# Hybrid attention block on eight cores: chunk slots by pairs, an early slot in the gates' memory, halves at two inputs, norm rows loaded one by one

## The chip, the cores and the metric

One Trainium2 chip, eight cores. Every core runs the same program on its own 64 of the 512 tokens, with all tokens before them recomputed where they are needed; no core talks to another. The time is device microseconds of the slowest core. A core has a matrix engine (TensorE, in the rows PE for matmuls and PEld for weight loads), VectorE (DVE), ScalarE (ACT), GpSimd (POOL), SyncE (SP, which here issues every transfer) and 16 DMA engines.

## The reference, cut to what matters

```
for l in range(DEPTH):                                   # one layer, d_model 1024, 16 + 512 tokens
    u = rms_norm(h, norm_mix_pre[l]) @ w_in[l]
    u_sb, u_rw, gate_sb, gate_rw = jnp.split(u, cut, axis=-1)
    sq, sk, sv = jnp.split(u_sb, 3, axis=-1)
    o_sb = stick_breaking_attention(sq, sk, sv)          # 8 heads of 64
    u_rw = token_shift(u_rw, rw_shift_mu[l])
    rr, rk, rv, rxw, rxa, rxg = jnp.split(u_rw, rw_cut, axis=-1)
    o_rw = rwkv7_time_mix(rr, rk, rv, rxw, rxa, rxg, ...)  # 8 heads of 64, a scan over the tokens
    merged = (jax.nn.sigmoid(gate_sb) * (o_sb @ w_branch_sb[l])
              + jax.nn.sigmoid(gate_rw) * (o_rw @ w_branch_rw[l]))
    h = h + rms_norm(merged @ w_out[l], norm_mix_post[l])
    f = rms_norm(h, norm_ffn_pre[l])
    f = (jax.nn.silu(f @ w_ffn_gate[l]) * (f @ w_ffn_up[l])) @ w_ffn_down[l]   # d_ff 2816
    h = h + rms_norm(f, norm_ffn_post[l])
```

## The kernel before

All numbers are fp32, and a core's program is written out by hand: each engine has its own list, semaphores join them, and nothing is scheduled by a tool. `ORDER_PE`, `ORDER_ACT`, `ORDER_DVE` and `ORDER_POOL` give the order of the middle stage.

The first stage (to about 140 us) computes keys, values and the like for all tokens: 17 weight units of 512 KB, each split into a high and a low part and used in three products on the matrix engine (line 1161). The middle stage (to about 279 us) runs attention and the scan over nine chunks of 64 tokens with many small matmuls (line 1254). The scan's operands lie in `at`, `bt`, `kt`, `vv`, four tiles of 4 pairs of heads x 9 chunks x 64 columns; `ab_t` and `kv_t` (`abkv`) are views that take two of these tiles as one of 8 pairs. Between them stand the large matmuls of the core's own tokens (`own_unit`, line 1232): gate units g0 to g15, then four branch units of attention (`b0` to `b3`) in the middle stage. The tail then has four branch units of the scan, eight of the output matrix, 48 of the gate and up matrices of the ffn and 22 of its down matrix.

Each of these units uses one load. There are 111 loads, numbered as they are used: 0 to 8 are the core's own query and scan inputs, 9 to 24 the gate units (load 16 is g7, 17 is g8, 21 is g12), 25 to 32 the branches, 33 to 40 the output matrix, 41 to 88 gate and up of the ffn, 89 to 110 its down matrix. SP issues them in this order (`load_own`, line 530). A load goes into a slot of memory of 4 KB in each partition, and SP waits until what was in the slot is done with. Slots come from a ring that grows: 16 in the first stage's memory, four more from load 25 on (attention's keys, chunk 1), eleven from load 29 on (sums, chunk 3, attention), four from load 50 on (chunks 4 to 7, one slot in each of the four tiles, free with chunk 7's product `Z`). Two of the first 16 are lent: they are used once, and then hold the norm rows (`gain`, `gain_last`) and the residual. `own_used` counts the units that are done, `own_landed` tells when a load has landed. Loads from 9 to 56 also wait until the load three places before them has landed (`IN_FLIGHT`, `PACED`).

The tail's vectors are 128 x 512: the two halves of the 1024 columns stand on the two halves of the partitions. DVE multiplies the branches by the gates (`m0`, `m1`) and adds them (`merged`), the matrix engine turns the sum in four pieces, ACT copies it (`mgT`), and the eight output units use it; the same happens ahead of the ffn (`f_in`, `fT`). `keep_on` puts idle matmuls in between. A wait that matters here: ahead of its tail DVE waits until `tail_in` says that all four rows (two gains, the residual, the last gain) have landed.

Of the kernel before, what the change touches and what calls it, by code (L numbers as in the profile page):

```python
# [8 lines left out]
ALU = mybir.AluOpType  # L9
# [94 lines left out]
IN_FLIGHT, PACED = 3, W_FFN + 2 * KT  # L104
KEYS_AT, MORE_AT, LAST_FROM, GAINS_AT = 25, 29, 50, 48

# [52 lines left out]
WARM = 128  # L159
KEEP = (6, 3, 3, 11, 5, 3)  # L160

# [10 lines left out]
def build(nc, xt_in, w_a, w_own, w_ffn2, w_down, decay_up, aaa_up, gate_up, vecs, gains, x_own, kf, kb, out):  # L172
    with ExitStack() as ctx:
# [33 lines left out]
        h_own_at = cursor[0]  # L207
        h_own = sb("h_own", [P, KT, OWN + 1])
        gate_t = [sb(f"gate_{n}", [P, 512]) for n in ("sb", "rw")]
        qT = sb("qT", [P, PAIRS, OWN])  # L210
# [128 lines left out]
        for i in sorted(range(SPL), key=lambda i: (i - N_IN) % SPL):  # L339
# [3 lines left out]
        early_slots = RAW + SPL  # L343
        ring += slots_in(f"used{N_IN - 1}", free_a + 4096 * (RAW + 2 * SPL), free_a + 4096 * late_slots)


# [140 lines left out]
        def cur(k):  # L487
# [4 lines left out]

        TAIL_ACT = ["mgT", "out_sq", "out_root", "fT", "f_sq", "f_root", "root_set", "down_sq", "down_root"]
        TAIL_DVE = ["gains", "x_gain", "m0", "m1", "merged", "out_both", "out_rec", "f_in", "out_gain", "out_res", "f_rec",
                    "down_gain", "down_rec", "down_res"]
        TAIL_PE = ["mrg_tp", "out_sum", "f_tp", "f_sum", "down_sum"]

        @block.sync
        def _(sp):
            def load_unit(u):  # L500
                if u >= RAW:
                    sp.wait_ge(w_split, u - RAW + 1)
                sp.dma_start(raw3(u), w_a[u]).then_inc(w_in_raw[u % RAW], 16)

            def load_own(n):
                since = ring[slot_of[n]][0]
                if before[n]:
                    sp.wait_ge(own_used, before[n][-1] + 1)
                elif since.startswith("split"):
                    sp.wait_ge(w_split, int(since[5:]) + 1)  # L510
                elif since.startswith("used"):
# [12 lines left out]
                if n < W_FFN + 4 * KT:  # L524
                    src = w_own[n]
                elif n < W_DOWN:
                    src = w_ffn2[n - W_FFN - 4 * KT]
# [136 lines left out]
        def _(act):  # L664
# [174 lines left out]

            act.wait_ge(tail_pe, TAIL_PE.index("mrg_tp") + 1)  # L840
            s_.activation(mgT[:].rearrange("p c h n -> p (c h n)"), bank(7), ACT.Copy).then_inc(tail_act, 1)
            act.wait_ge(own_used, W_FFN)
            norm_root("out", bank(6))
            act.wait_ge(tail_pe, TAIL_PE.index("f_tp") + 1)
            s_.activation(fT[:].rearrange("p c h n -> p (c h n)"), bank(5), ACT.Copy).then_inc(tail_act, 1)
            act.wait_ge(tail_dve, TAIL_DVE.index("out_res") + 1)
# [17 lines left out]
        def _(dve):  # L864
# [260 lines left out]
            root_of("out", 2)  # L1125
            v_.scalar_tensor_tensor(ztok[:], ztok[:], small[:, 2:3], x_gain[:], ALU.mult, ALU.add).then_inc(tail_dve, 1)
            dve.wait_ge(tail_dve, TAIL_DVE.index("f_in") + 1)
            v_.scalar_tensor_tensor(mrg[1][:], bank(6), small[:, 2:3], gain[:, 0, :], ALU.mult, ALU.mult).then_inc(tail_dve, 1)
# [21 lines left out]
        def _(pe):  # L1150
# [370 lines left out]
            def fold_sum(what):  # L1521
                pe.wait_ge(tail_act, TAIL_ACT.index(f"{what}_sq") + 1)
                t_.matmul(bank(7, 1), fold, small[:, 0:1], start=True, stop=True).then_inc(tail_pe, 1)

            keep_on(KEEP[0])
            pe.wait_ge(tail_dve, TAIL_DVE.index("merged") + 1)
# [6 lines left out]
            fold_sum("out")  # L1533
            keep_on(KEEP[4])
            pe.wait_ge(tail_dve, TAIL_DVE.index("f_in") + 1)
            turn(ztok, 5, 4).then_inc(tail_pe, 1)
            keep_on(KEEP[5])
            pe.wait_ge(tail_act, TAIL_ACT.index("fT") + 1)

# [10 lines left out]
            for q, w in enumerate(FQ):  # L1550
                for m in range(2):
                    for k in range(KT):
                        own_unit(W_FFN + (2 * q + m) * KT + k, 3 * m + q, fT[:, k % 4, k // 4, :], k == 0, k == KT - 1)
                        if q == 0 and m == 0 and k == 3:
                            fold_sum("f")
# [86 lines left out]
```

## Time and profile before

| what | us |
|---|---|
| median of three runs | 375.23 |
| the three runs | 367.69, 375.23, 375.71 |
| the profiled execution | 369.31 |
| its span on the slowest core | 367.5 |
| spans of the eight cores | 357.1 to 367.5 |
| PE busy, share of the span | 323.0 (88%) |
| DVE busy, share | 194.4 (53%) |
| ACT busy, share | 129.7 (35%) |
| DMA engines, share of the span on the data queue | 61.3% |

The profile is one execution on the chip, and shows the slowest core. A view by stretches gives, for each stretch of time, every engine's busy time (with its instructions), the granted share of the matrix engine's clock, the busy share of the 16 DMA engines and GB/s. The chain of waits follows the work that ended last backwards, each step to what released it. A matmul's end is modelled, so a busy matrix engine is not one at its peak.

### The profile page before, as it was taken

How to read it: one execution, taken by the hardware profiler on the slowest of the kernel's cores; microseconds unless marked ns; L12 is line 12 of the kernel's file. 1: busy time of each engine (PE TensorE's matmuls, PEld its weight loads, DVE VectorE, ACT ScalarE, POOL GpSimd, SP SyncE). 2: the span in 40 equal slices, each digit the busy share in tenths (PEclk: the TensorE clock that was granted, in tenths of full speed). 3: DMA queues.
4: the chain of work that ended last, by engine and by line, in shares of the span. 5: the costliest groups of instructions: out<-in, count | busy, mean ns of one | idle time of the engine just before them, and what ended most of it. 6: DMA issues, size and time to landing. Idle time of an engine off the chain costs nothing.

```text
span 367.5 us, 10182 instructions; the slowest of 8 cores (357.1 to 367.5 us)
## 1 busy us (share of the span) xinstructions
PE 323.0 (88%) x4546; PEld 231.0 (63%) x4546; DVE 194.4 (53%) x318; ACT 129.7 (35%) x204; POOL 57.3 (16%) x74
## 2 busy tenths in 40 slices
PE   6799999999999967987779888779598999999973
PEld 6699999999999854467665654556264453334210
DVE  1989587979797662463879724557244031001001
ACT  3934175666647241141871502323040130101021
POOL 0031414152535621000210101110000000000000
PEclk9899999999999998996969989999699999999998
DMA  7993312221313478892430288945889999999991
GB/s 173 300 290 120 116 60 78 81 71 61 114 63 103 124 185 282 270 268 91 137 98 4 92 227 284 310 129 189 274 246 303 324 297 319 323 302 301 306 351 47
DMA packets 35963, 70.88 MB, mean 193 GB/s; under 512 B 3536, under 2 KB 20048, under 8 KB 35920
## 3 DMA queue, kind: packets, MB, share of 16 engines
q1 hardware_dynamic: 35920, 70.24, 61.3%
q8 instruction: 36, 0.59, 0.7%
q14 instruction: 7, 0.06, 0.1%
HBM read 69.96 MB, written 0.26 MB: 191 GB/s over the span
## 4 chain that ended last, share of the span: by engine, by line
PE 79%; issue 8%; DMA 6%; DVE 3%; ACT 2%; POOL 0%; SPq 0%; DVEq 0%; POOLq 0%; ACTq 0%
PE psum L1161 26%; PE psum L1232 21%; PE psum L1254 16%; DMA own_w_used<-in_w_down 4%; PE psum L1381 2%; DMA w_raw<-in_w_a 2%; PE psum L1441 2%; DVE h_lo L882 1%; PE psum L1215 1%; PE psum L1452 1%; PE psum L1206 1%; PE psum L1384 1%; PE psum L1239 1%; PE psum L1478 1%; PE psum L1289 1%
## 5 line engine op out<-in xcount | busy, mean ns | idle before, releaser
L1161 PE MATMUL psum<-h_hi,w_hi 128*128 128x264 f32 x272 | 58.4, 296 | 5.3 <-DVE h_lo L882 4.6
L1161 PE MATMUL psum<-h_lo,w_hi 128*128 128x264 f32 x272 | 55.9, 287 | 0.0
L1161 PE MATMUL psum<-h_hi,w_lo 128*128 128x264 f32 x272 | 55.8, 287 | 0.0
L1161 PEld LDWEIGHTS psum<-h_hi,w_hi 128*128 128x128 f32 x272 | 43.0, 191 | 8.8 <-DVE w_lo L869 3.9
L1161 PEld LDWEIGHTS psum<-h_lo,w_hi 128*128 128x128 f32 x272 | 42.7, 190 | 0.0
L1161 PEld LDWEIGHTS psum<-h_hi,w_lo 128*128 128x128 f32 x272 | 42.6, 190 | 0.0
L749 ACT ACTIVATE w_inv<-psum 128x512 f32<-128x512 f32 (+1 forms) x25 | 13.9, 555 | 57.8 <-PE psum L1254 57.5
L869 DVE TENSOR_TENSOR w_lo<-w_raw,w_hi 128x1024 fp32r<-128x1024 f32 x17 | 23.2, 1365 | 17.8 <-ACT w_hi L671 17.7
L671 ACT ACTIVATE w_hi<-w_raw 128x1024 fp32r<-128x1024 f32 x17 | 17.9, 1055 | 32.6 <-PE psum L1161 26.8
L980 DVE COPY_PREDICATED x_inv<-byte_masks,psum 128x512 f32<-128x512 uint8 (+1 forms) x20 | 13.5, 674 | 28.1 <-PE psum L1254 28.1
L1254 PE MATMUL psum<-w_inv,xt 64*64 64x64 f32 x576 | 14.8, 234 | 10.2 <-issue 9.3
L985 DVE STREAM_TRANSPOSE xt<-x_inv 64x256 f32<-64x256 f32 (+1 forms) x50 | 20.6, 413 | 0.7
L1254 PEld LDWEIGHTS psum<-x_inv,aab 64*64 64x64 f32 x704 | 14.4, 146 | 9.2 <-issue 4.3
L1254 PEld LDWEIGHTS psum<-w_inv,xt 64*64 64x64 f32 x576 | 11.4, 142 | 12.5 <-issue 7.1
L1254 PE MATMUL psum<-x_inv,aab 64*64 64x64 f32 x704 | 17.7, 236 | 0.2 <-DVE x_inv L980 0.2
L857 ACT ACTIVATE act_t<-psum 128x512 f32<-128x512 f32 (+1 forms) x3 | 1.7, 562 | 45.2 <-PE psum L1239 45.2
L1232 PE MATMUL psum<-own_w_used,f_t 128*64 128x512 f32 (+1 forms) x68 | 14.0, 544 | 0.0
L927 DVE RECIPROCAL rnorm<-ksq 128x528 f32<-128x528 f32 x4 | 13.8, 3453 | 0.1
L1145 DVE TENSOR_TENSOR z_tok<-psum,gain_last 128x512 f32<-128x512 f32 x1 | 0.7, 692 | 24.9 <-ACT squares L836 24.9
L1232 PE MATMUL psum<-own_w_used,h_own 128*64 128x512 f32 x48 | 13.6, 673 | 0.0
L655 POOL TENSOR_TENSOR b_t<-b_t,p_chunk 128x256 f32<-128x256 f32 x8 | 5.0, 621 | 50.8 <-PE psum L1254 50.6
L1136 DVE SCALAR_TENSOR_TENSOR ffn_act<-psum,small,ffn_sig 128x512 f32<-128x512 f32 (+1 forms) x3 | 2.1, 706 | 17.8 <-ACT ffn_sig L854 17.8
(309 smaller groups left out, 608.8 us busy)
## 6 DMA issues: line engine op xcount, KB each, us to landing
own_w_used<-in_w_own SPq DMA_DIRECT2D x27, 512.0 KB, 5.9
w_raw<-in_w_a SPq DMA_DIRECT2D x17, 512.0 KB, 4.2
own_w_split<-in_w_own SPq DMA_DIRECT2D x12, 512.0 KB, 3.9
own_w_attention<-in_w_own SPq DMA_DIRECT2D x12, 512.0 KB, 7.4
own_w_used<-in_w_down SPq DMA_DIRECT2D x7, 512.0 KB, 14.0
own_w_sums<-in_w_own SPq DMA_DIRECT2D x6, 512.0 KB, 6.6
own_w_used<-in_w_ffn SPq DMA_DIRECT2D x8, 384.0 KB, 9.0
own_w_attention<-in_w_down SPq DMA_DIRECT2D x6, 512.0 KB, 9.9
```

The lines of the kernel that those rows point to most:

```text
L655: g.tensor_tensor(t, t, pcb, ALU.mult).then_inc(mix_pool, 1)
L671: s_.activation(w_hi[u % SPL][:], raw[u % RAW][:], ACT.Copy).then_inc(w_hi_done, 1)
L749: s_.activation(ww[:, :, 0:m, :], sides(IB, 0, m), ACT.Copy).then_inc(mix_act, 1)
L869: v_.tensor_sub(w_lo[u % SPL][:], raw[u % RAW][:], w_hi[u % SPL][:].bitcast(F32)).then_inc(w_split, 1)
L927: v_.reciprocal(rnorm[:], ksq[:]).then_inc(prep_dve, 1)
L980: v_.copy_predicated((x_t if j == LAST else xx)[:, :, 0:m, :], mask, sides(IB, 256, m)).then_inc(mix_dve, 1)
L985: ins = v_.transpose(side_of(x_t, head(hd), 1, m), side_of(xx, head(1 - hd), 1, m))
L1161: mm = t_.matmul(o, w[:, k * P:(k + 1) * P], xs[:, k, c0:c1], start=(k == 0 and i == 0), stop=(k == KT - 1 and i == 2))
L1232: mm = t_.matmul(psum[64 * h:64 * h + 64, b, 0:w].rearrange("p (a n) -> p a n", a=parts(n)), lhs, in_slot(n)[:, h], start=first, stop=last)
L1254: mm = t_.matmul(psum[rows(p, hd, moved), bnk + p // 2, o0:o0 + n], w(k, p), m(k, p), start=first, stop=last, skip_group_check=True)
L1381: t_.matmul(psum[64 * i:64 * i + 64, 4, :], h_own[:, n, 1 - i:OWN + 1 - i], w[:, 0:512], start=(n == 0), stop=(n == KT - 1))
L1441: mm = t_.matmul(o, kT[:, p, k0:k0 + P], q_two[:, p, :, :], start=True, stop=True, skip_group_check=True)
```

## The change

The sigmoids' memory `gate_t` (two tiles of 512 columns) becomes a slot for one load before the gates are computed; load 16 goes there, and SP issues it with unit 8 of the first stage. The slot is lent like the two under the norm rows, so the first ring has 17 slots, three of them lent, and the numbers from which the ring grows move by one. The four slots in chunks 4 to 7 are cut otherwise: two in chunks 4 and 5 and two in chunks 6 and 7, each over two tiles, free with chunk 5's and chunk 7's `Z`. The four norm rows are no longer issued together after load 48 but one each after loads 47, 51, 55 and 59, with the residual third. Ahead of the output matrix and of the ffn, sums, turns and copies work on 256 columns at a time, and the order in which the weights of these matrices are taken follows (`BY_SIDE`). There are fewer idle matmuls (`KEEP`).

```diff
-KEYS_AT, MORE_AT, LAST_FROM, GAINS_AT = 25, 29, 50, 48
+KEYS_AT, MORE_AT, LAST_FROM, GAINS_AT = 26, 30, 51, (47, 51, 55, 59)
-KEEP = (6, 3, 3, 11, 5, 3)
+KEEP = (3, 1, 3, 5, 1)
+SIDE = 256
+BY_SIDE = (0, 1, 4, 5, 2, 3, 6, 7)
...
+        ring += slots_in("unsigned", gate_at, gate_at + 4096)
+        lent = range(len(ring) - 3, len(ring))
+        assert len(ring) == W_GATE_RW
...
-            LAST_FROM: [(f"chunk{C1_4}", t[:, :, 4 * C:8 * C]) for t in (at, bt, kt, vv)],
+            LAST_FROM: [(f"chunk{c + 1}", t[:, :, c * C:(c + 2) * C]) for c in (4, 6) for t in abkv],
-        lent = (len(ring) - 2, len(ring) - 1)
...
-                if early_slots + IN_FLIGHT <= n < PACED:
+                if early_slots + IN_FLIGHT <= n < PACED and n != lent[-1]:
...
+                if u == 8:
+                    load_own(lent[-1])
...
-            for n in range(early_slots):
+            for n in (*range(lent[-1]), *range(lent[-1] + 1, N_OWN)):
                 load_own(n)
-            for n in range(early_slots, N_OWN):
-                load_own(n)
-                if n == GAINS_AT:
-
+                if n in GAINS_AT:
                     sp.wait_ge(own_used, lent_until)
-                    for dst, src in ((gain[:, 0, :], gains[0]), (gain[:, 1, :], gains[1]), (gain_last[:], gains[2]),
-                                     (resid[:], x_own)):
-                        sp.dma_start(dst, src).then_inc(tail_in, 16)
+                    dst, src = ((gain[:, 0, :], gains[0]), (gain[:, 1, :], gains[1]), (resid[:], x_own),
+                                (gain_last[:], gains[2]))[GAINS_AT.index(n)]
+                    sp.dma_start(dst, src).then_inc(tail_in, 16)
...
-            v_.tensor_mul(mrg[1][:], bank(1), gate_t[1][:]).then_inc(tail_dve, 1)
-            dve.wait_ge(tail_dve, TAIL_DVE.index("m1") + 1)
-            v_.tensor_add(mrg[0][:], mrg[0][:], mrg[1][:]).then_inc(tail_dve, 1)
+            for i in range(2):
+                c = slice(SIDE * i, SIDE * i + SIDE)
+                v_.tensor_mul(mrg[1][:, c], psum[:, 1, c], gate_t[1][:, c]).then_inc(tail_dve, 1)
+                dve.wait_ge(tail_dve, TAIL_DVE.index(("m1", "m1b")[i]) + 1)
+                v_.tensor_add(mrg[0][:, c], mrg[0][:, c], mrg[1][:, c]).then_inc(tail_dve, 1)
...
-            turn(mrg[0], 7, 4).then_inc(tail_pe, 1)
+            turn_side(mrg[0], 7, 0)
             keep_on(KEEP[1])
-            pe.wait_ge(tail_act, TAIL_ACT.index("mgT") + 1)
-            for k in range(KT):
-                own_unit(W_OUT + k, 6, mgT[:, k % 4, k // 4, :], k == 0, k == KT - 1)
+            pe.wait_ge(tail_dve, TAIL_DVE.index("merged1") + 1)
+            turn_side(mrg[0], 4, 1)
+            for j, k in enumerate(BY_SIDE):
+                if j % 4 == 0:
+                    pe.wait_ge(tail_act, TAIL_ACT.index(f"mgT{j // 4}") + 1)
+                own_unit(W_OUT + j, 6, mgT[:, k % 4, k // 4, :], j == 0, j == KT - 1)
...
```

The first place is SP's list of transfers around the norm rows, before. The names are slots: `own_w_split...` and `own_w_used...` lie in the first stage's memory, `a_t` to `v_t` are the chunk slots; the first two rows are loads 47 and 48.

```order
L530 DMA own_w_split150_172<-in_w_own 128x1024 [waits own_w_landed13,own_w_used]
L530 DMA own_w_split160_173<-in_w_own 128x1024 [waits own_w_landed0,own_w_used]
L555 DMA gain_rows_197<-in_gains 128x512 [waits own_w_used]
L555 DMA gain_rows_197<-in_gains 128x512
L555 DMA gain_last_198<-in_gains 128x512
L555 DMA resid_199<-in_x_own 128x512
L530 DMA own_w_used150_174<-in_w_own 128x1024 [waits own_w_landed1,own_w_used]
L530 DMA a_t_82<-in_w_own 128x4x256 [waits own_w_landed2,mix_pe]
L530 DMA b_t_83<-in_w_own 128x4x256 [waits own_w_landed3,mix_pe]
L530 DMA k_t_84<-in_w_own 128x4x256 [waits own_w_landed4,mix_pe]
L530 DMA v_t_85<-in_w_own 128x4x256 [waits own_w_landed31,mix_pe]
```

The same place after the change, from load 47 on:

```order
L542 DMA own_w_split140_171<-in_w_own 128x1024 [waits own_w_landed12,own_w_used]
L566 DMA gain_rows_198<-in_gains 128x512 [waits own_w_used]
L542 DMA own_w_split150_172<-in_w_own 128x1024 [waits own_w_landed13,own_w_used]
L542 DMA own_w_split160_173<-in_w_own 128x1024 [waits own_w_landed0,own_w_used]
L542 DMA own_w_used150_174<-in_w_own 128x1024 [waits own_w_landed1,own_w_used]
L542 DMA ab_t_86<-in_w_own 128x8x128 [waits own_w_landed2,mix_pe]
L566 DMA gain_rows_198<-in_gains 128x512 [waits own_w_used]
L542 DMA kv_t_87<-in_w_own 128x8x128 [waits own_w_landed3,mix_pe]
L542 DMA ab_t_86<-in_w_own 128x8x128 [waits own_w_landed4,mix_pe]
L542 DMA kv_t_87<-in_w_own 128x8x128 [waits own_w_landed32,mix_pe]
```

Three ordinary loads (48, 49, 50), each waiting for a unit's use, now stand between the first norm row and the first chunk slot, where one load (49) stood; the chunk slots have 8 pieces of 128 numbers in a partition, where they had 4 of 256.

The second place is DVE's list at the start of the tail, before: the products with the norm rows, then `m0`, `m1` and their sum.

```order
L1102 TENSOR_TENSOR y_own<-p_own,qT 128x256 [waits mix_dve]
L1106 TENSOR_TENSOR both_gains<-gain_rows 128x512 [waits tail_in]
L1107 TENSOR_TENSOR x_gain<-resid,gain_rows 128x512
L1110 TENSOR_TENSOR merge_157<-psum,gate_sb 128x512 [waits own_w_used,mix_act]
L1112 TENSOR_TENSOR merge_158<-psum,gate_rw 128x512 [waits own_w_used]
L1114 TENSOR_TENSOR merge_157<-merge_157,merge_158 128x512 [waits tail_dve]
```

And after:

```order
L1120 TENSOR_TENSOR y_own<-p_own,qT 128x256 [waits mix_dve]
L1124 TENSOR_TENSOR both_gains<-gain_rows 128x512 [waits tail_in]
L1125 TENSOR_TENSOR x_gain<-resid,gain_rows 128x512
L1128 TENSOR_TENSOR merge_157<-psum,gate_sb 128x512 [waits own_w_used,mix_act]
L1132 TENSOR_TENSOR merge_158<-psum,gate_rw 128x256 [waits own_w_used]
L1134 TENSOR_TENSOR merge_157<-merge_157,merge_158 128x256 [waits tail_dve]
L1132 TENSOR_TENSOR merge_158<-psum,gate_rw 128x256
L1134 TENSOR_TENSOR merge_157<-merge_157,merge_158 128x256 [waits tail_dve]
```

The second product and the sum are cut in two, side by side; the wait for the norm rows stands where it stood, ahead of them all.

## Rows read from the trace of the kernel before

**Rows 1.** Chain of waits, core 4: start us, us, what.
```profile
344.27 16.27 DMA own_w_used<-in_w_down
```
**Rows 2.** Timeline of the matrix engine, then busy times in the last stretch.
```profile
346.21 2.75 PE L1232 MATMUL psum<-own_w_attention,act_t 128*64 128x512 f32 x12
...
349.00:361.70 12.70, 9.11 (x35) 1.89 (x35) 0.00 (x0) 1.98 (x3) 0.00 (x0) 1.00 0.76 271
```
**Rows 3.** DMA queue of the data, 280 to 349 us: packets, MB, share of 16 engines.
```profile
q1 hardware_dynamic: 15106, 21.31, 99.3%
```
**Rows 4.** Stretches: us, busy PE, PEld, DVE, ACT, POOL, clock, DMA share, GB/s.
```profile
252.00:254.00 2.00, 1.93 (x48) 0.92 (x42) 1.61 (x5) 0.29 (x1) 0.00 (x0) 1.00 0.29 51
254.00:256.00 2.00, 2.00 (x106) 1.92 (x108) 1.05 (x3) 0.85 (x4) 0.00 (x0) 1.00 1.00 366
...
258.00:260.00 2.00, 0.00 (x0) 0.00 (x0) 0.00 (x0) 0.00 (x0) 0.00 (x0) 0.79 1.02 299
...
262.00:264.00 2.00, 2.00 (x50) 1.38 (x47) 1.08 (x3) 0.00 (x0) 0.00 (x0) 0.50 0.61 209
264.00:266.00 2.00, 2.00 (x8) 0.47 (x4) 1.04 (x4) 0.00 (x0) 0.00 (x0) 0.50 0.83 239
266.00:268.00 2.00, 1.93 (x68) 1.32 (x64) 0.00 (x0) 0.47 (x2) 0.00 (x0) 1.00 0.55 112
```
**Rows 5.** Chain of waits: gate units 8, 10 and 12, and what follows.
```profile
242.59 1.01 PE psum L1232 x4
...
249.88 1.01 PE psum L1232 x4
...
255.90 1.01 PE psum L1232 x4
...
257.29 4.43 issue
```
**Rows 6.** Timeline of SP: start us, us, engine, line, transfer, how many.
```profile
251.31 1.40 SPq L555 DMA_DIRECT2D gain_rows<-in_gains  x2
...
253.76 0.46 SPq L530 DMA_DIRECT2D own_w_used<-in_w_own  x1
254.66 0.55 SPq L530 DMA_DIRECT2D a_t<-in_w_own  x1
...
273.43 2.70 SPq L530 DMA_DIRECT2D own_w_scores<-in_w_own  x2
```
**Rows 7.** Spans and mean granted clock by core.
```profile
core 4: 367.5 us, clock 0.955
...
core 7: 363.0 us, clock 0.952
```
**Rows 8.** Chain of waits in 20 to 70 us, by line.
```profile
by line: PE psum L1161 89.8%; PE psum L1215 4.4%; PE psum L1206 3.6%; PE psum L1195 1.8%; issue 0.7%
```
**Rows 9.** Data queue in 184-186, 261-262, 315.3-319 and 22-23 us.
```profile
q1 hardware_dynamic: 1342, 0.68, 113.3%
...
q1 hardware_dynamic: 372, 0.39, 108.2%
...
q1 hardware_dynamic: 1365, 1.02, 101.0%
...
q1 hardware_dynamic: 624, 0.33, 122.5%
```
**Rows 10.** Instruction queue in 257 to 262 us: packets, MB, share.
```profile
q8 instruction: 1, 0.02, 2.5%
```
**Rows 11.** Timeline at the start of the tail.
```profile
278.60 0.42 DVE L1099 TENSOR_TENSOR p_own<-psum,p_own 128x256 f32<-128x256 f32 x1 [1.04 <-PE psum L1506]
...
279.40 0.68 DVE L1106 TENSOR_TENSOR both_gains<-gain_rows 128x512 f32<-128x512 f32 x1
...
283.24 0.69 DVE L1112 TENSOR_TENSOR merge<-psum,gate_rw 128x512 f32<-128x512 f32 x1 [1.95 <-PE psum L1232]
...
286.06 1.08 PE L1232 MATMUL psum<-kv_t,merged_t 128*64 128x512 f32 x4
```

More of the change, by code:

```diff
@@ L208, in build @@
         h_own = sb("h_own", [P, KT, OWN + 1])
+        gate_at = cursor[0]
         gate_t = [sb(f"gate_{n}", [P, 512]) for n in ("sb", "rw")]
@@ L490, in build @@
         rstd = small[0:OWN, 8:8 + HEADS]
-        TAIL_ACT = ["mgT", "out_sq", "out_root", "fT", "f_sq", "f_root", "root_set", "down_sq", "down_root"]
-        TAIL_DVE = ["gains", "x_gain", "m0", "m1", "merged", "out_both", "out_rec", "f_in", "out_gain", "out_res", "f_rec",
+        TAIL_ACT = ["mgT0", "mgT1", "out_sq", "out_root", "fT0", "fT1", "f_sq", "f_root", "root_set", "down_sq", "down_root"]
+        TAIL_DVE = ["gains", "x_gain", "m0", "m1", "merged0", "m1b", "merged1", "out_both", "out_rec", "f_in0", "f_in1", "out_gain", "out_res", "f_rec",
                     "down_gain", "down_rec", "down_res"]
-        TAIL_PE = ["mrg_tp", "out_sum", "f_tp", "f_sum", "down_sum"]
+        TAIL_PE = ["mrg_tp0", "mrg_tp1", "out_sum", "f_tp0", "f_tp1", "f_sum", "down_sum"]
         @block.sync
@@ L503, in load_unit, with by_side @@
                 sp.dma_start(raw3(u), w_a[u]).then_inc(w_in_raw[u % RAW], 16)
+            def by_side(n):
+                return n - (n - W_OUT) % KT + BY_SIDE[(n - W_OUT) % KT]
             def load_own(n):
@@ L510, in load_own @@
                     sp.wait_ge(w_split, int(since[5:]) + 1)
+                elif since == "unsigned":
+                    pass
                 elif since.startswith("used"):
@@ L520, in load_own @@
                     sp.wait_ge(mix_pe, upto(MIX_PE, "seq", int(since[5:]), "Z"))
-                if early_slots + IN_FLIGHT <= n < PACED:
+                if early_slots + IN_FLIGHT <= n < PACED and n != lent[-1]:
                     landed_in, at_ = own_landed(n - IN_FLIGHT)
                     sp.wait_ge(landed_in, at_)
-                if n < W_FFN + 4 * KT:
+                if n < W_OUT:
                     src = w_own[n]
+                elif n < W_FFN + 4 * KT:
+                    src = w_own[by_side(n)]
                 elif n < W_DOWN:
-                    src = w_ffn2[n - W_FFN - 4 * KT]
+                    src = w_ffn2[by_side(n) - W_FFN - 4 * KT]
                 else:
@@ L838, in norm_root, with keep_side @@
                 s_.activation(small[:, 1:2], bank(7, 1), ACT.Sqrt, bias=small[:, 6:7], scale=1.0 / D).then_inc(tail_act, 1)
-            act.wait_ge(tail_pe, TAIL_PE.index("mrg_tp") + 1)
-            s_.activation(mgT[:].rearrange("p c h n -> p (c h n)"), bank(7), ACT.Copy).then_inc(tail_act, 1)
+            def keep_side(t, i, b):
+                s_.activation(t[:, 2 * i:2 * i + 2, :, :].rearrange("p c h n -> p (c h n)"), bank(b, SIDE),
+                              ACT.Copy).then_inc(tail_act, 1)
+            for i in range(2):
+                act.wait_ge(tail_pe, TAIL_PE.index(f"mrg_tp{i}") + 1)
+                keep_side(mgT, i, (7, 4)[i])
             act.wait_ge(own_used, W_FFN)
             norm_root("out", bank(6))
-            act.wait_ge(tail_pe, TAIL_PE.index("f_tp") + 1)
-            s_.activation(fT[:].rearrange("p c h n -> p (c h n)"), bank(5), ACT.Copy).then_inc(tail_act, 1)
+            for i in range(2):
+                act.wait_ge(tail_pe, TAIL_PE.index(f"f_tp{i}") + 1)
+                keep_side(fT, i, (5, 4)[i])
             act.wait_ge(tail_dve, TAIL_DVE.index("out_res") + 1)
@@ L1111, in _ @@
             dve.wait_ge(own_used, W_OUT)
-            v_.tensor_mul(mrg[1][:], bank(1), gate_t[1][:]).then_inc(tail_dve, 1)
-            dve.wait_ge(tail_dve, TAIL_DVE.index("m1") + 1)
-            v_.tensor_add(mrg[0][:], mrg[0][:], mrg[1][:]).then_inc(tail_dve, 1)
+            for i in range(2):
+                c = slice(SIDE * i, SIDE * i + SIDE)
+                v_.tensor_mul(mrg[1][:, c], psum[:, 1, c], gate_t[1][:, c]).then_inc(tail_dve, 1)
+                dve.wait_ge(tail_dve, TAIL_DVE.index(("m1", "m1b")[i]) + 1)
+                v_.tensor_add(mrg[0][:, c], mrg[0][:, c], mrg[1][:, c]).then_inc(tail_dve, 1)
             def root_of(what, to):
@@ L1125, in _ @@
             root_of("out", 2)
-            v_.scalar_tensor_tensor(ztok[:], ztok[:], small[:, 2:3], x_gain[:], ALU.mult, ALU.add).then_inc(tail_dve, 1)
-            dve.wait_ge(tail_dve, TAIL_DVE.index("f_in") + 1)
+            for i in range(2):
+                c = slice(SIDE * i, SIDE * i + SIDE)
+                v_.scalar_tensor_tensor(ztok[:, c], ztok[:, c], small[:, 2:3], x_gain[:, c], ALU.mult,
+                                        ALU.add).then_inc(tail_dve, 1)
+            dve.wait_ge(tail_dve, TAIL_DVE.index("f_in1") + 1)
             v_.scalar_tensor_tensor(mrg[1][:], bank(6), small[:, 2:3], gain[:, 0, :], ALU.mult, ALU.mult).then_inc(tail_dve, 1)
@@ L1523, in fold_sum, with turn_side @@
                 t_.matmul(bank(7, 1), fold, small[:, 0:1], start=True, stop=True).then_inc(tail_pe, 1)
+            def turn_side(src, b, i):
+                for j in range(2):
+                    mm = t_.transpose(psum[:, b, j * P:(j + 1) * P], src[:, SIDE * i + j * P:SIDE * i + (j + 1) * P], ident)
+                mm.then_inc(tail_pe, 1)
             keep_on(KEEP[0])
-            pe.wait_ge(tail_dve, TAIL_DVE.index("merged") + 1)
-            turn(mrg[0], 7, 4).then_inc(tail_pe, 1)
+            pe.wait_ge(tail_dve, TAIL_DVE.index("merged0") + 1)
+            turn_side(mrg[0], 7, 0)
             keep_on(KEEP[1])
-            pe.wait_ge(tail_act, TAIL_ACT.index("mgT") + 1)
-            for k in range(KT):
-                own_unit(W_OUT + k, 6, mgT[:, k % 4, k // 4, :], k == 0, k == KT - 1)
+            pe.wait_ge(tail_dve, TAIL_DVE.index("merged1") + 1)
[4 more added lines that the diff above has]
+                own_unit(W_OUT + j, 6, mgT[:, k % 4, k // 4, :], j == 0, j == KT - 1)
             keep_on(KEEP[2])
             fold_sum("out")
+            keep_on(KEEP[3])
+            pe.wait_ge(tail_dve, TAIL_DVE.index("f_in0") + 1)
+            turn_side(ztok, 5, 0)
+            pe.wait_ge(tail_dve, TAIL_DVE.index("f_in1") + 1)
+            turn_side(ztok, 4, 1)
             keep_on(KEEP[4])
[L1535 to L1538, printed above, removed]
             def down(ks):
@@ L1551, in _ @@
                 for m in range(2):
-                    for k in range(KT):
-                        own_unit(W_FFN + (2 * q + m) * KT + k, 3 * m + q, fT[:, k % 4, k // 4, :], k == 0, k == KT - 1)
-                        if q == 0 and m == 0 and k == 3:
+                    for j, k in enumerate(BY_SIDE):
+                        if q == 0 and m == 0 and j % 4 == 0:
+                            pe.wait_ge(tail_act, TAIL_ACT.index(f"fT{j // 4}") + 1)
+                        own_unit(W_FFN + (2 * q + m) * KT + j, 3 * m + q, fT[:, k % 4, k // 4, :], j == 0, j == KT - 1)
+                        if q == 0 and m == 0 and j == 3:
                             fold_sum("f")
```

## The prediction, made before the changed kernel ran

> **What bounds the kernel now.** I read the chain of waits from its end backwards. It ends in one transfer: the last load of the down matrix is issued at 344.27 us and lands 16.27 us later [rows 1]; only its matmuls, the last norm and the store follow. So I looked at the matrix engine just before that end. At 346.21 it still does three loads in 2.75 us, 0.92 us each; near the end it waits for loads, and in 349.0 to 361.7 it is busy 9.11 of 12.70 us [rows 2]. It has 3.6 us of slack there: what makes the matrix engine alone faster buys nothing, what makes the loads arrive later is paid in full. The DMA view says how fast they come: from 280 to 349 us 21.31 MB, 309 GB/s, at a share of 99.3% [rows 3]. A load of 512 KB (524,288 bytes) is therefore 1.70 us of this stream. The bytes do not change, so the time can only move with the idle time of the stream before 280 us, and with the rate.
>
> That idle time is in the table by stretches: the DMA share is 0.29 in 252 to 254, then full, and 0.61, 0.83 and 0.55 in the three stretches from 262 to 268 [rows 4]. The loads there wait for slots, hence for the gate units on the matrix engine [rows 5], and SP issues them in strict order [rows 6]. This is where the change has to be priced. The numbers are those of core 4, the slowest at 367.5 us; the next is core 7 at 363.0 [rows 7].
>
> **The change part by part.**
>
> *The sigmoids' memory as a slot.* Load 16 goes out with unit 8 of the first stage. There the matrix engine's own work is 89.8% of the chain between 20 and 70 us [rows 8], and no wait for a transfer is on it, so the load costs nothing; if it did delay a weight unit, at most its own 1.70 us. Every later load then runs one ahead of before, worth 1.70 us if it lasts. It does not last. The slot is lent, like the two under the norm rows. Before, load 45 waits for the use of load 16 (gate unit 7) and load 46 for that of 17 (gate unit 8); now 46 is again the first that waits for 17. Gate unit 8 ends at 242.59 + 1.01 = 243.60 [rows 5]. At that moment both kernels have loads up to 45 and no more; the new one has only been idle earlier. Term: 0, bounds -1.7 and 0.
>
> *Gains apart, and pairs of chunks.* Before, SP issues load 48 after gate unit 10 (250.89), four gain loads from 251.31, load 49 at 253.76 and load 50, into chunk memory, at 254.66 [rows 5, 6]; the queue is then full until 262 [rows 4]. Now load 50 takes an ordinary slot and waits for gate unit 12, which ends at 255.90 + 1.01 = 256.91, and the four chunk loads are 51 to 54, behind it on the same queue. That chunk 5 has been done for long is of no use there. So from gate unit 10 to gate unit 12, 6.0 us, the stream gets loads 48 and 49, 2 x 1.70 = 3.4 us: 2.6 us stay empty that four gain loads and load 50 filled. One gain load (256 KB, 0.85 us) now goes out after load 47, in the pause before gate unit 10. Term: 2.6 - 0.85 = +1.8 us. Bounds: -0.85 (before, the stream was itself nearly empty up to 254, so the hole may cost nothing) and +2.6. I take the middle term, because the share before is 1.00 from 254 on, and now it cannot be.
>
> *Shorter runs.* A chunk slot was 4 pieces of 256 numbers in a partition, now 8 of 128; the four loads of the output matrix go from packets of 1 KB to 512 bytes, and the four ffn loads that reuse the slots from 768 to 384. Packet times follow from count and share (share x 16 engines x window / count): 512 bytes, 1.133 x 32 us / 1342 = 27 ns; 1 KB, 1.082 x 16 / 372 = 46.5 ns; 768 bytes, 1.01 x 59.2 / 1365 = 44 ns [rows 9]. A load of 1,024 short packets takes 1024 x 27 / 16 = 1.73 us instead of 512 x 46.5 / 16 = 1.49: +0.24, four times, +1.0. No row has 384 bytes. On the line through 27 and 46.5 ns it is 22 ns, or 1.41 us, as much as the 768-byte load now (512 x 44 / 16 = 1.41); at 512 bytes' 27 ns it is +0.32. I take +0.1, four times. Term: +1.4, bounds 0 (if the rate is set by something else than packets) and +2.3.
>
> The window with the 260-byte rows of the input, 22 to 23 us, has 624 packets in 1.225 x 16 us, 31 ns on average, with long ones among them (0.33 MB is twice 624 x 260 bytes) [rows 9]. The Trainium skill (DMA: Bandwidth & Descriptors, Specifications) asks for transfers of 512 bytes or more, and says that smaller ones are read, modified and written. These 260-byte rows do not show a price of that kind. The case that it holds is the slow rival below.
>
> *The stall behind gate unit 12.* At 257.29 the matrix engine stops for 4.43 us with nothing that it waits for [rows 5]; from 258 to 260 no compute engine works at all, while the DMA share is 1.02 [rows 4]. In 257 to 262 a packet of the instruction queue passes [rows 10]: I read it as instructions that come late through a full queue. After this idle stretch the granted clock is 0.50, the lower of its two levels (1.2 of 2.4 GHz), until 266 [rows 4]. Now only load 49 and what is left of 48 stand in the queue before gate unit 12. I halve the stall. The stream gains what it lacked for it, idle (0.39 + 0.17 + 0.45) x 2 = 2.0 us in 262 to 268 [rows 4], half of it: -1.0, bounds -2.0 and 0.
>
> *Input halves.* From the first product to the output matrix's first matmul it is 283.24 to 286.06, 2.8 us [rows 11]. With halves, a product and a sum of 256 columns (0.42 us for one such row) come to 0.84 us where 2 x 0.69 stood, and turning and copying the second half lies beside matmuls: some 0.65 us, twice, off the matrix engine. At the end 0, because 3.6 us of waiting for loads stand behind it. Without that cover it would be -1.3. The smaller number of idle matmuls changes the same stretch, and costs nothing as long as the clock stays at 1.00.
>
> *The wait for the norm rows.* DVE does its first tail product at 279.40 [rows 11], after all four gain loads. The last of them is now issued behind load 59, which waits for the use of load 26 (the second branch unit; SP issued load 59 as the second of a row that ends at 276.13 [rows 6]) and stands behind a full queue: three loads or 5 us, so about 281. Queued behind that wait on DVE are three products of about 0.62 us and then m1, which starts at 283.24: 281 + 1.9 = 282.9 is just in time. If it is late by 1 us, the matrix engine is, and the 3.6 us hide it.
>
> **Sum.** 0 + 1.8 + 1.4 - 1.0 = +2.2 us. The profiled execution took 369.31 us (span 367.5): 371.5 us. The median shown is 375.23, of runs from 367.69 to 375.71; the profiled one is 1.6% below it, and the range has to hold that spread too. Cores without the long stall get +3.2 but stand 4.5 us or more below core 4 [rows 7], so core 4's case decides.
>
> **Rivals.**
> - *The lead stays and the stall goes.* If the empty queue lets the matrix engine reach gate units 8 to 12 earlier, the holes shrink as well: -1.7 - 2.0 + 1.4 = -2.3, 367.0 us; at best the 3.6 us of slack plus 1.3 of halves, 364.4. For it: the 4.43 us of stall. Against: loads 46 to 50 wait for the same units as before. Faster by over 2% (under 361.9) would need more than the matrix engine's slack gives.
> - *Short packets are dear*, the other side. If a 384-byte packet takes two 512-byte ones' time, 54 ns, a load takes 3.46 us, four of them +8.2 against the 768-byte loads: 371.5 - 0.4 + 8.2 = 379.3 us. It decides (over 376.7, so 1.4 us a load) from a packet of about 44 ns. For it: a load of 384 bytes a run stands on the stream that sets the end. Against: the 31 ns of the mixed 260-byte window. By the Trainium skill's rule (same page and section) this is what would happen.
> - *The stream has cover*: the holes fall where the queue before was as empty, and packets don't set the rate. Then nothing moves: 369.3 less 1 at most.
>
> **How the numbers follow.** Forecast 0.50, its own range 369 to 374; cover 0.14; lead and stall 0.25, with 0.07 beyond 2%; dear packets 0.11, with 0.10 beyond 2%. About 2% is what a measurement of this kernel can tell from no change. So faster 0.07, same 0.83, slower 0.10. The range goes down to 365.5, which leaves out the best part of the lead, and up to 377.5, for the spread of the runs; what lies outside is under 0.2.
>
> **What would show it.** The chain still ends in a transfer of the down matrix. DMA share between gate units 10 and 12 is lower than before, and load 50 goes out right behind gate unit 12. Loads into ab_t and kv_t of w_ffn2 show packets of 384 bytes at 20 to 27 ns. The stall behind gate unit 12 is under 3 us. DVE's first tail product starts at the landing of gain_last. I am wrong if the chain ends on the matrix engine, if the stream is full from gate unit 10 on, if a 384-byte packet takes 44 ns or more, or if DVE's wait passes 3.6 us.

## The result and the profile after

| kernel | median, us | lowest to highest | ratio to before, 95% interval |
|---|---|---|---|
| before, beside it | 371.46 | 364.82 to 375.71 | 1 |
| after | 373.57 | 370.70 to 390.10 | 1.0117 [1.0074, 1.0160] |

A ratio compares undisturbed executions only; in some executions one die runs at a lower clock, and the medians still hold those. The change makes the kernel 1.2% slower (4.3 us of 369.31, by its interval 2.7 to 5.9), less than the 2% that counts as a difference. The profiled execution took 371.48 us; its slowest core is another one than before [rows 7].

```profile
core 3: 369.4 us, clock 0.946
...
core 6: 361.8 us, clock 0.969
```

The chain of waits of core 3 (start, us, what) answers to [rows 1] and [rows 5]:

```profile
255.21 1.01 PE psum L1255 x4
256.22 0.39 PE psum L1277 x15
256.60 1.14 issue
...
263.40 1.73 issue
...
272.26 9.32 DMA gain_last<-in_gains
...
284.34 0.69 PE psum L1551 x2
...
348.43 14.05 DMA own_w_used<-in_w_down
...
362.53 1.10 PE psum L1255 x4
```

The end is as before: a transfer of the down matrix, then its four matmuls. The stall behind gate unit 12 is 1.14 us where it was 4.43, but that was core 4; on core 3 it was 2.04 us before the change, and now a second stop of 1.73 us follows. New is a piece of 9.32 us: the last norm row. It is what DVE waits for at the start of the tail; DVE's and the matrix engine's rows of the timeline answer to [rows 11]:

```profile
281.61 0.69 DVE L1124 TENSOR_TENSOR both_gains<-gain_rows 128x512 f32<-128x512 f32 x1 [6.04 <-DMA gain_last<-in_gains]
...
284.34 0.69 PE L1551 MATMUL psum<-consts,merge 128*128 128x128 f32 x2 [4.20 <-DVE merge L1134]
...
285.81 1.98 PE L1255 MATMUL psum<-ab_t,merged_t 128*64 128x512 f32 x4
```

The matrix engine stands still for 4.20 us there. The stretches (us, then busy PE, PEld, DVE, ACT, POOL, clock, DMA share, GB/s; as [rows 4]) show what the clock does:

```profile
250.00:252.00 2.00, 2.00 (x86) 1.49 (x84) 1.55 (x4) 0.38 (x1) 0.00 (x0) 1.00 0.45 81
...
256.00:258.00 2.00, 0.86 (x34) 0.58 (x36) 1.09 (x3) 0.00 (x0) 0.00 (x0) 1.00 0.11 14
...
285.00:290.00 5.00, 5.00 (x19) 1.88 (x19) 0.09 (x1) 0.77 (x2) 0.00 (x0) 0.62 0.79 301
...
313.00:315.00 2.00, 2.00 (x12) 0.72 (x10) 0.00 (x0) 0.00 (x0) 0.00 (x0) 1.00 1.00 401
317.00:318.00 1.00, 1.00 (x8) 0.41 (x6) 0.00 (x0) 0.00 (x0) 0.00 (x0) 1.00 1.03 287
319.00:321.00 2.00, 2.00 (x12) 0.84 (x12) 0.31 (x1) 1.18 (x2) 0.00 (x0) 1.00 0.57 121
```

Behind the pause the mean granted clock is 0.62 in 285 to 290, so part of that stretch ran at the lower of the two levels (1.2 of 2.4 GHz): four matmuls in 1.98 us, where four took 1.08 us before [rows 11]. The 0.11 in 256 to 258 is the hole ahead of load 50 that the prediction expected. The last three rows are the new thing, in the middle of the ffn's loads: at the same share the stream moves 401 GB/s in whole rows (a peak of 2 us) and 287 in pieces of 384 bytes, and then it runs half dry (0.57, 121 GB/s), although SP still has more than twenty loads to issue. SP's timeline there, start and us of each issue:

```profile
306.89 0.33 SPq L542 DMA_DIRECT2D own_w_used<-in_w_ffn  x1
307.75 0.55 SPq L542 DMA_DIRECT2D ab_t<-in_w_ffn  x1
308.61 5.93 SPq L542 DMA_DIRECT2D kv_t<-in_w_ffn  x1
314.58 2.98 SPq L542 DMA_DIRECT2D ab_t<-in_w_ffn  x1
317.60 1.15 SPq L542 DMA_DIRECT2D kv_t<-in_w_ffn  x1
```

The second eight-piece load is 5.93 us in its issue and the third 2.98. In the kernel before, the third of the four loads that stood there, in four pieces each, was held too; the next one then took 0.91 us:

```profile
308.02 4.46 SPq L530 DMA_DIRECT2D k_t<-in_w_ffn  x1
```

The DMA view of 317 to 318 us has the packets of 384 bytes alone (packets, MB, share): 1.033 x 16 us / 755 = 22 ns each.

```profile
DMA packets 755, 0.29 MB, mean 287 GB/s; under 512 B 754, under 2 KB 754, under 8 KB 755
## 3 DMA queue, kind: packets, MB, share of 16 engines
q1 hardware_dynamic: 755, 0.29, 103.3%
```

In 318 to 319 us the share is 0.47:

```profile
DMA packets 325, 0.12 MB, mean 121 GB/s; under 512 B 325, under 2 KB 325, under 8 KB 325
## 3 DMA queue, kind: packets, MB, share of 16 engines
q1 hardware_dynamic: 325, 0.12, 47.5%
```

### The profile page after: what moved, and what is told of

Its sections match the earlier page's. It is cut to its first block, busy times and chain, and to the rows that moved or that the text cites. A ratio compares the mean times of both kernels' runs of the same rounds, so it can differ in the third digit from the quotient of the medians.

```text
span 369.4 us, 10160 instructions; the slowest of 8 cores (361.8 to 369.4 us)
## 1 busy us (share of the span) xinstructions
PE 323.5 (88%) x4532; PEld 230.0 (62%) x4532; DVE 194.7 (53%) x321; ACT 130.0 (35%) x206; POOL 57.2 (15%) x74
## 4 chain that ended last, share of the span: by engine, by line
PE 78%; DMA 8%; issue 7%; DVE 3%; ACT 2%; POOL 0%; SPq 0%; DVEq 0%; POOLq 0%; ACTq 0%
PE psum L1184 26%; PE psum L1255 21%; PE psum L1277 16%; DMA own_w_used<-in_w_down 4%; DMA gain_last<-in_gains 3%; PE psum L1404 2%; DMA w_raw<-in_w_a 1%; PE psum L1464 1%; PE psum L1238 1%; PE psum L1475 1%; DVE h_lo L900 1%; PE psum L1501 1%; PE psum L1229 1%; PE psum L1407 1%; PE psum L1312 1%
## 5 line engine op out<-in xcount | busy, mean ns | idle before, releaser
L1184 PEld LDWEIGHTS psum<-h_hi,w_lo 128*128 128x128 f32 x272 | 43.1, 193 | 0.0
L608 POOL TENSOR_TENSOR csum_x<-csum,sig_w 128x528 f32<-128x528 f32 x4 | 6.8, 1702 | 29.1 <-DVE csum L953 29.1
```

The costliest lines, as they stand in the source:

```text
L608: g.tensor_sub(csum_x[:], csum[:], sig_w[:]).then_inc(prep_pool, 1)
L1184: mm = t_.matmul(o, w[:, k * P:(k + 1) * P], xs[:, k, c0:c1], start=(k == 0 and i == 0), stop=(k == KT - 1 and i == 2))
```

## The experiments

Three theories were set against each other first. H: the loss is in the stream of loads, by the hole at gate unit 12 (the prediction's step). W: it is DVE's wait for the last norm row. P: it is the short pieces. In all runs below ratios are to the kernel before, measured beside them.

**Two ways to take the wait or the late rows away.** `last_apart` gives the last norm row a semaphore of its own, waited for only where it is used; `gains_together` issues the four rows behind load 48 again.

```diff
...
+                    sp.dma_start(dst, src).then_inc(last_in if n == GAINS_AT[-1] else tail_in, 16)
-            dve.wait_ge(tail_in, 64)
+            dve.wait_ge(tail_in, 48)
...
```

> The changed kernel with a semaphore of its own for the last norm row, which is needed only at the very end; DVE's tail begins when the other three have landed. The order of the loads stays. Theory H: the matrix engine has slack at the end, so nothing moves, ratio 1.010 to 1.013. Theory W: the idle of the matrix engine ahead of the output matrix (3.0 to 5.9 us on the eight cores) shrinks to under 1.5 us, loads 66 to 74 leave earlier, and 1.5 to 3 us come back: ratio 1.004 to 1.008. Theory P: 1.012.

Measured 1.0123 [1.0070, 1.0176]. In its trace the output matrix's first four matmuls run at full speed, and start 4 us earlier in the span:

```profile
281.65 1.08 PE L1257 MATMUL psum<-ab_t,merged_t 128*64 128x512 f32 x4
```

The end doesn't move: the wait is real, and no gain shows without it. W's 1.5 to 3 us don't come back, though the interval still allows the lower end of them.

> The changed kernel with the four norm rows issued together after load 48 again, all else as changed. The changed kernel stands at 1.0117 of the one before, about +4.3 us. Theory H (holes): the rows filled the pause between gate units 10 and 12, so the hole of 2.6 us less the 0.85 us loaded earlier goes: -1.8 us, ratio about 1.007. Theory W (DVE's wait for the last row makes the output matrix's units late, so loads 66 and on leave late): the wait goes too; -3 us or more, ratio 1.004 or less, and DVE's first tail product starts right behind y_own, not 6 us later. Theory P (short packets): no change, 1.012.

Measured 1.0038 [0.9988, 1.0087]. That is 0.79% below the changed kernel, between H's figure and W's, and P's 1.012 lies outside. As `last_apart` took W's wait away and gained nothing, the wait alone doesn't explain it.

**Chunk slots.** `chunk_tiles` puts the old line of the four tiles back; `chunks_from_50` sets `LAST_FROM` to 50 again, so that load 50 goes into chunk memory.

```diff
-            LAST_FROM: [(f"chunk{c + 1}", t[:, :, c * C:(c + 2) * C]) for c in (4, 6) for t in abkv],
+            LAST_FROM: [(f"chunk{C1_4}", t[:, :, 4 * C:8 * C]) for t in (at, bt, kt, vv)],
```

> The changed kernel with the slots of chunks 4 to 7 cut as before: one in each of the four tiles, free with chunk 7, runs of 1 KB and 768 bytes, still from load 51 on. Theory P: the short runs cost 1.4 us as forecast (+0.24 for each of four loads, +0.1 for each of four others): ratio about 1.008. If they are hidden by something else: 1.012. Theories H and W: nothing, since load 51 goes out behind gate unit 12 in either case, when chunk 7 is done.

Measured 0.9961 [0.9915, 1.0007]: the largest difference of the four, where the forecast gave this part +1.4 us.

> The changed kernel with the chunk slots taken from load 50 on instead of 51: load 50 goes into chunk 5's memory and need not wait for gate unit 12. Theory H: load 50 and 51 fill the hole behind gate unit 11, 1 to 2 us earlier; -1 to -1.5 us, ratio 1.008 to 1.009. Theory W: DVE's wait shrinks only by what the last row lands earlier (1 to 2 us), ratio about 1.008 too, but then the idle time of the matrix engine ahead of the output matrix is the smaller by it. Theory P: 1.012.

Measured 1.0032 [0.9979, 1.0084], 0.85% below the changed kernel, a little more than H forecast. Three parts, each undone alone, give back 0.8 to 1.6% of a loss of 1.2%: they are not costs that simply add. The largest is the pairs', so the next question was what they cost, and where. From the landings of the loads I took, as a mean over the eight cores, the time from load 82's landing to load 88's and to load 110's, the last.

**Is it the 384 bytes, or the number of pieces?** `output_only` puts the four pair slots behind the five slots that follow them in the ring, at load 84, so that down loads of 512-byte pieces use them. `before_pairs` has the pair slots alone, in the kernel before. `after_again` is the changed kernel once more.

```diff
+            if n == 84:
+                queue = queue[4:9] + queue[0:4] + queue[9:]
```

> The changed kernel, with the ring turned by four places at load 84, so that the four last gate and up loads (84 to 87, 384 numbers wide) take ordinary slots and the chunk slots are used again only by loads of the down matrix, in pieces of 512 bytes. Theory S (the cost is that of the four loads in pieces of 384 bytes, on the stream that sets the end): the time from load 83's landing to load 88's falls from about 7.9 us to about 6, and the ratio is 0.996 to 1.004, like the kernel with the chunk slots in four tiles. Rival T (eight pieces in a partition cost the same at 512 bytes, by their number): the loss moves to the down loads, ratio 1.008 to 1.014.

Measured 1.0105 [1.0058, 1.0151]; loads 83 to 88 take 7.1 us where the changed kernel's take 8.9, but the down loads behind them 39.6 where they took 37.6. The loss moved with the pieces: theory T (their number), against S (the 384 bytes), which I had thought likelier. SP's rows show the same long issues, now with down loads:

```profile
317.69 4.88 SPq L544 DMA_DIRECT2D kv_t<-in_w_down  x1
322.62 3.48 SPq L544 DMA_DIRECT2D ab_t<-in_w_down  x1
```

> The kernel before with one edit alone: chunks 4 to 7 as slots by pairs of chunks, from load 50 as before. Theory S: the four ffn loads that use these slots (83 to 86) take 2 us longer here too, which stands at the end: ratio 1.005 to 1.012. Rival X (the pairs cost only together with the later gains and the early slot): 0.998 to 1.003.

Measured 1.0064 [1.0032, 1.0095]. The pairs alone make a kernel slower.

> The changed kernel as it is, measured again beside the three others, so that their differences are taken on one chip. Every theory: the ratio to the kernel before is 1.008 to 1.016, as in the first comparison (1.0117).

Measured 1.0118 [1.0070, 1.0166].

> The changed kernel with two of its parts undone: the chunk slots in four tiles again, and the four norm rows together after load 48 again. What is left of the change is the early slot and the input halves. If the two costs add (Theory S and a price of the gains apart of 0.8%), the ratio is 0.985 to 0.992. Rival O (both undo the same idle time of the stream, so only one counts): 0.994 to 0.999, like the tiles alone.

Measured 0.9993 [0.9960, 1.0026]: what is left of the change, the early slot, the halves and the chunk slots from load 51, moves nothing that shows.

**Fewer eight-piece loads.** `used_once` lets the pair slots leave the ring at load 84, `whole_slots` also the slots in chunks 1 to 3, which have eight pieces in the kernel before too. The edit is that of `whole_slots`.

```diff
+            if n == 84:
+                queue = [i for i in queue if not ring[i][0].startswith("chunk")]
```

> The changed kernel, but the pair slots of chunks 4 to 7 leave the ring at load 84: they carry the four output loads once, and then neither ffn nor down loads. Theory T (a run of four loads in eight pieces a partition costs, with 384 as with 512 bytes a piece, where the stream sets the end): both costs go, the time from load 83's landing to load 88's is about 6 us, no loss follows in the down loads, ratio 0.996 to 1.005. Rival G (the loss is ahead of the tail, where the gains and the output loads are): 1.008 to 1.014, as the changed kernel.

Measured 1.0050 [1.0019, 1.0081]: at the upper end of what T forecast, and below G. It has as many eight-piece loads behind load 82 as the kernel before, and is still 0.5% slower, so part of the loss lies ahead of that load.

> As the one ahead of it, and the four slots in chunks 1 to 3 (also eight pieces in a partition, there before the change too, used by loads 94, 95, 99 and 100) leave the ring at load 84 as well, so that every later load lands in whole rows of 4 KB. Theory T: the 2.3 us that load 96 takes behind two such loads become 1.7, and their own packets go, 1 to 2 us in all: ratio 0.3 to 0.5% below the one ahead of it. Rival N (loads of 512-byte pieces that don't stand four in a row cost nothing): the same ratio as the one ahead of it, or above it by what the fewer slots cost.

Measured 0.9977 [0.9940, 1.0015]. The DMA view of 318 to 350 us, before (core 4), after (core 3) and here (core 7), in this order:

```profile
DMA packets 6972, 9.82 MB, mean 307 GB/s; under 512 B 314, under 2 KB 5169, under 8 KB 6971
## 3 DMA queue, kind: packets, MB, share of 16 engines
q1 hardware_dynamic: 6971, 9.80, 99.7%
```
```profile
DMA packets 8282, 9.08 MB, mean 284 GB/s; under 512 B 2677, under 2 KB 6773, under 8 KB 8281
## 3 DMA queue, kind: packets, MB, share of 16 engines
q1 hardware_dynamic: 8281, 9.06, 95.7%
```
```profile
DMA packets 3064, 10.56 MB, mean 330 GB/s; under 512 B 341, under 2 KB 341, under 8 KB 3063
## 3 DMA queue, kind: packets, MB, share of 16 engines
q1 hardware_dynamic: 3063, 10.55, 99.7%
```

A full stream (99.7%) of whole rows moves 330 GB/s, with four eight-piece loads in it 307: a share of 100% says that the engines have packets, not how much these carry.

**The same in the kernel before.** `before_whole` is the kernel before without the slots of chunks 1 to 3 from load 83 on; `tiles_whole`, `whole_together` and `whole_from_50` have the changed kernel without eight-piece loads behind load 84, with one part of the change undone in each: the pairs, the late rows, the start at load 51.

```diff
+            if n == 83:
+                queue = [i for i in queue if ring[i][0] not in ("chunk1", "chunk3")]
```

> The kernel before with one edit: the four slots in chunks 1 to 3 (eight pieces in a partition) leave the ring at load 83, so that the down loads land in whole rows or in four pieces. Theory T (an eight-piece load costs about 0.6 us where the stream sets the end, 0.7% for four): 0.990 to 0.996. Rival N (the price is one of the changed kernel alone, where SP is late for another reason): 0.998 to 1.002.

Measured 0.9903 [0.9866, 0.9940], the fastest of all, and faster than both kernels. Its DMA view of the same 32 us (core 2), the last rows from issue to landing (KB each, median us):

```profile
DMA packets 3028, 10.32 MB, mean 322 GB/s; under 512 B 324, under 2 KB 481, under 8 KB 3027
...
own_w_attention<-in_w_down SPq DMA_DIRECT2D x6, 512.0 KB, 17.8
```

In the kernel before, loads into the same slots landed 9.9 us after their issue: SP now stands that much further ahead.

```profile
own_w_attention<-in_w_down SPq DMA_DIRECT2D x6, 512.0 KB, 9.9
```

> The changed kernel with the chunk slots in four tiles again (four pieces of 1 KB or 768 bytes), and without the slots in chunks 1 to 3 from load 84 on. Theory T: no eight-piece load is left behind load 67; 0.988 to 0.994, as the tiles alone were 0.9961 and four such loads are 0.7%. Rival E (the stream's rate is the bound once, and behind it the matrix engine): not below 0.996.

Measured 0.9958 [0.9923, 0.9993].

> The changed kernel with whole rows of 4 KB from load 84 on (that gave 0.9977), and the four norm rows together behind load 48 again. If the rows apart cost 0.8%, as the two first runs with them together seemed to say, 0.987 to 0.993. Rival (the rows apart cost nothing, as in the kernel before, 1.0002): 0.995 to 1.000.

Measured 0.9926 [0.9884, 0.9968].

> The changed kernel with whole rows from load 84 on (0.9977), and the chunk slots from load 50 on instead of 51, so that no ordinary load waits for gate unit 12 ahead of them. The prediction's step (a hole of 2.6 us between gate units 10 and 12, +1.8 us in the sum): 0.4 to 0.6% faster than with 51, 0.991 to 0.995. Rival (the hole is filled again before the tail): 0.996 to 1.000.

Measured 0.9950 [0.9911, 0.9990].

From load 82's landing to the last one's, by the number of eight-piece loads behind load 82 (means over eight cores, from the landings):

| eight-piece loads | kernels | us |
|---|---|---|
| none, or one | before_whole, tiles_whole, whole_slots, whole_together, whole_from_50 | 42.1 to 43.1 |
| four | before, chunk_tiles, tiles_together, used_once, before_gains_apart, before_gains_51 | 44.6 to 45.7 |
| eight | after (46.4), after_again, gains_together, last_apart, chunks_from_50, output_only, before_pairs, before_pairs_gains, before_pairs_gains_51 | 46.1 to 47.6 |

The three groups don't overlap. The means of the groups are 42.7, 45.0 and 46.8: 2.3 us for the first four and 1.8 for the next: about half a microsecond for each such load, with 384 as with 512 bytes a piece.

This table begins at load 82. In the profiled executions of the kernels before and after, the last load landed 3.7 us later after the change (means over eight cores): 1.4 us of that arose behind load 82, and 2.3 ahead of it. The part ahead is unsure, as `output_only` and `after_again` are alike up to load 83 and load 82 landed 1.8 us apart in them.

**The norm rows and load 50 by themselves**, in the kernel before: late rows alone, late rows with pairs, and both again with the chunk slots from load 51.

> The kernel before with the norm rows one each behind loads 47, 51, 55 and 59, and nothing else. The prediction's step on the gains: load 50 still goes into chunk memory behind load 49, so the hole between gate units 10 and 12 is only that of the three rows that go out later (2.6 us of loads): 0 to 0.6%, ratio 1.000 to 1.006. Rival R (rows that go out later leave the queue to the loads, and later they are cheap): 0.994 to 0.999.

Measured 1.0002 [0.9967, 1.0038].

> The kernel before with two edits: the pair slots from load 50, and the norm rows one each behind loads 47, 51, 55 and 59. Theory A (gains apart cost 0.3% by themselves, and that adds): the pairs alone gave 1.0064, so 1.008 to 1.012. Rival I (gains apart cost only because load 50 lost its chunk slot to the early slot's numbering): as the pairs alone, 1.004 to 1.008.

Measured 1.0070 [1.0030, 1.0109].

> The same with the chunk slots in four tiles as before: norm rows apart and chunk slots from load 51. Theory B: 0.5% above the norm rows alone (1.0002), 1.003 to 1.008. Rival F: 0.998 to 1.002.

Measured 1.0026 [0.9993, 1.0060].

> The kernel before with the pair slots, the norm rows apart, and the chunk slots from load 51 instead of 50, so that load 50 takes an ordinary slot and waits for gate unit 12. Theory B (the prediction's step: that wait leaves a hole which is not filled again, +1.8 us or 0.5%): 1.010 to 1.014, the whole loss of the changed kernel. Rival F (the hole is filled later, or lay where the stream was idle before): 1.005 to 1.008, as with load 50 in chunk memory (1.0070).

Measured 1.0089 [1.0054, 1.0125]. Load 51 in place of 50 added 0.24% and 0.19%, some 0.8 us: between the two theories, and neither step is clear of zero.

## Why the prediction was off, point by point

- **What bounds the kernel**: as read. The end is a load of the down matrix in both kernels, and the 4 us that the matrix engine gained in `last_apart` bought nothing that shows.
- **Early slot**, term 0, and **input halves**, 0 at the end: as measured together (0.9993, by the interval -1.5 to +1.0 us, with load 51's wait among them), not one by one.
- **Shorter runs**, term +1.4, bounds 0 and +2.3: this is the step that failed, by its size. The pairs alone cost 0.64% (2.4 us, by the interval 1.2 to 3.5, which still holds 1.4), and undoing them in the changed kernel gave back 1.56%. Plainest is the part for the four ffn loads, +0.4 and at most +1.3: four more eight-piece loads behind load 82 cost 1.8 us. The term priced packets, and those came out as priced: 22 ns for 384 bytes. What it left out is the stream that runs dry behind such loads: shares of 0.47 in 318 to 319 and of 0.57 in 319 to 321 are 1.4 us without packets, while SP had been held in their issue. The rest of the term, +1.0, stood on the four output loads. `whole_slots` has these in eight pieces and `tiles_whole` in four: 0.9977 and 0.9958 are 0.7 us apart, give or take 1.9, so it is neither shown nor excluded. The term also looked only at loads that the change touches; the kernel before pays as much for four of its down loads.
- **Dear packets**, the slow rival: it had the place right and the mechanism wrong. A 384-byte packet takes 22 ns, not 44 or more. The Trainium skill (DMA: Bandwidth & Descriptors, Specifications) asks for 512 bytes or more for the full rate. Here 512-byte pieces lost as much per load as 384-byte ones, so that line isn't the border between cheap and dear in these runs.
- **Gains apart and load 50**, term +1.8: the hole came where it was expected (0.11 in 256 to 258; load 50 behind gate unit 12). In the kernel before, late rows alone cost nothing (1.0002), and load 50's wait about 0.8 us, if anything. In the changed kernel, undoing them gave back more: 0.79% and 0.85%, and 0.51% and 0.27% once the eight-piece loads were gone, neither of these two clear of zero. A hole that is filled again before the tail would fit the kernel before; that isn't shown. What the term is worth there stays open.
- **The stall halved**, term -1.0: no run showed a gain from it, and it was not tried apart. It rested on core 4, which was the slowest in that one execution; after the change core 3 is, and its two stops come to 2.87 us where one of 2.04 stood.
- **The wait for the norm rows**, "just in time": wrong as an event. The row landed at 281.58, as estimated (about 281), but on this core the work ahead of it was done earlier than I had put it: DVE waits 6.04 us and the matrix engine 4.20, over the 3.6 that the prediction had named as a sign of being wrong, and then it runs at the lower clock. The price at the end, nothing, was right as far as `last_apart` can tell, for the reason given, the slack: the output matrix starts at 285.81 us, and before the change it started at 286.06.
- **The base.** The sum stood on the profiled 369.31 us. That was near: the kernel before has medians of 367.5 to 371.5 in the comparisons. The 375.23 of three runs was not its usual time. On that base the forecast said +0.6%, measured is +1.2%. Beside 375.23 the same number reads as a gain, and that wasn't so. That the profiled execution took 371.48 us, where the sum said 371.5, is luck: beside it the kernel before took 364.82 us in its fastest run, and the change cost twice what was forecast.

The pairs, late rows and load 51 together cost the kernel before 0.89% (3.3 us, by the interval 2.0 to 4.6), and the rest of the change -0.07%; the 1.17% measured lies within the intervals. So of the +2.2 us in the sum the pairs took about 1 us more, the gains and load 50 about 1 us less, and the 1 us for the stall never came. One thing doesn't fit well: the pairs cost 0.64% in the kernel before, but undoing them in the changed kernel gave back 1.56% (1.0117 to 0.9961). These are 0.9% apart, with intervals that come to about 0.7% together, and the late rows and load 50 differ the same way. How the parts act on one another in the changed kernel stays open.

## What to carry to other kernels

Price a load that stands on the bounding stream by its pieces and by its bytes: a slot that is free earlier is no gain if it cuts a load into 1,024 pieces where 128 or 512 would do. Look for such loads in the kernel as it stands: taking four of them out of the last 28, by two lines that let their slots leave the ring, was worth 1% (0.6 to 1.3% by the interval) and beats both kernels. And a wait in the chain of waits is a candidate until a run takes it away.

## What the runs showed of the hardware

A run of loads in short pieces holds the engine that issues it: 5.93 and 2.98 us for issues that take 0.33 to 0.55 us in the rows ahead of them, while the stream falls to 121 GB/s. At 314.54, when the second short load was through, the loads not yet landed had 4 x 128 + 2 x 1,024 = 2,560 pieces. One reading is that the queue holds a number of pieces and not of bytes. The landings speak against its simplest form. Behind load 82 in the changed kernel (core 3), SP was held for 2 us or more in six issues; at the end of each, 3 to 6 loads were out, with 2,176 to 3,200 pieces. In `whole_slots` (core 7) it was held so twice, with 11 loads out, 1,408 rows. So SP stops at no fixed number of loads or bytes, and not at one number of pieces either; short pieces let it run only a third to a half as many loads ahead. The median load into the first stage's slots lands 4.3 us after its issue, on the page of the changed kernel:

```profile
own_w_split<-in_w_own SPq DMA_DIRECT2D x12, 512.0 KB, 4.3
```

Two loads of 384 KB are about 2 us of stream at 401 GB/s. With few loads out, the stream would run dry between them. The counts fit this, but no run varied the queue alone, and it isn't shown.
